# Output norm divided between three engines, first expert set's loads issued between the trunk's, one down product ordered by weight blocks

## The diff under test

Four edits. (1) The loads of the first set's places are no longer issued in one list behind the trunk's last block: extra0 goes behind block 15, extra1 behind block 16, and the others, in a new order, behind block 17. The down blocks of set 0 are loaded in halves, the first halves ("high") as soon as the last but one half product is done. (2) The load of the routing bias goes from GpSimd's start to behind its first two other loads. (3) The down product of set 6 takes the two weight blocks one after the other, and its neighbours (gate-up and the two combines of set 5) stand in another order. (4) The final gain is loaded when set 6's down product is done; GpSimd multiplies the first row half by it, ScalarE scales that by the reciprocal root, VectorE makes only the second row half.

```diff
-FIRST_SET = ["extra0", "extra3", "extra1", 0, "extra2", 1, 2, "hT", 4, 5, "junk", "yg"]
+BEHIND_BLOCK = {NT - 3: ["extra0"], NT - 2: ["extra1"], NT - 1: ["extra3", 0, "extra2", 1, 2, "high", "hT", "rest", "junk", "yg"]}
...
# sync engine
-                def held_set():
-                    for s in FIRST_SET:
+                def held_set(places):
+                    for s in places:
                         if s in ("extra0", "extra1", "extra2", "extra3"):
                             n = int(s[-1])
                             if n == 0:
                                 sp.wait_ge(half_ps, at(half_ps, l, 2 * B_PROJ))
                                 sp.wait_ge(score_ps, at(score_ps, l))
                             elif n == 1:
                                 sp.wait_ge(o_lo_made, at(o_lo_made, l))
...
-                        if s >= 4:
-                            sp.wait_ge(half_ps, at(half_ps, l))
+                        if s == "high" or s == "rest":
+                            sp.wait_ge(half_ps, at(half_ps, l, HALVES - 1 if s == "high" else HALVES))
+                            c = slice(0, BLK // 2) if s == "high" else slice(BLK // 2, BLK)
+                            for n in range(4, 6):
+                                sp.dma_start(ring[:, n, c], stream[l * PER_LAYER + NT + n, :, c]).then_inc(slot_in[n], 16)
+                            continue
...
+                    held_set(BEHIND_BLOCK.get(i, ()))      # in the loop over the trunk's blocks
...
                 def one_set(g, first, last):
                     if first:
-                        held_set()
                         return
...
# GpSimd
-            pool.dma_start(rbias[:], ...).then_inc(rbias_in, 16)
             for l in range(L):
...
                 pool.dma_start(wup[:], a["up"][l]).then_inc(up_in, 16)
                 pool.dma_start(cbias[:].rearrange("p h t -> p (h t)"), a["rel"][l]).then_inc(cb_in, 16)
+                if not l:
+                    pool.dma_start(rbias[:], ...).then_inc(rbias_in, 16)
                 low_part(l, 0)
...
-            pool.wait_ge(down_ps, at(down_ps, L - 1))
+            pool.wait_ge(down_ps, at(down_ps, L - 1, NG - 1))
             pool.dma_start(fgain, a["final_gain"].partition_broadcast(P)).then_inc(fgain_in, 16)
+            pool.wait_ge(fgain_in, at(fgain_in, 0, 1))
+            for half in range(2):
+                c = slice(half * 512, half * 512 + 512)
+                pool.wait_ge(x_added, at(x_added, L - 1, 4 * NG + 2 * half + 1))
+                pool.tensor_tensor(outs[0][:, c], x[:, 0, c], fgain[:, c], ALU.mult).then_inc(gained, 1)
             pool.wait_ge(var_ready, at(var_ready, L, 1))
...
# TensorE
+            def down_by_pairs(l, g):
+                pe.wait_ge(hidT_sb, at(hidT_sb, l, turn_of(g) + 1))
+                pe.wait_ge(yg_sb, at(yg_sb, l, 2 * g))
+                for pair in range(2):
+                    pe.wait_ge(slot_in[4 + pair], at(slot_in[4 + pair], l, g + 2))
+                    w = slot(4 + pair).rearrange("p (e f n) -> p e f n", e=2, f=2)
+                    for half in range(2):
+                        for f in range(2):
+                            for e in range(2):
+                                j = 2 * pair + e
+                                ins = mm(ps[j * SLOTS:(j + 1) * SLOTS, 4 + half, :], hidT[:, f, j * SLOTS:(j + 1) * SLOTS],
+                                         w[:, e, f, half * 512:(half + 1) * 512], f == 0, f == 1)
+                        if pair:
+                            ins.then_inc(down_ps if half else down_half, 1)
...
                 g = NG - 2
                 gate_up(l, g, 0)
+                gate_up(l, g, 1)
                 combine(l, g - 1, 0, 6)
-                gate_up(l, g, 1)
+                gate_up(l, g, 2)
                 combine(l, g - 1, 1, 6)
-                gate_up(l, g, 2)
                 gate_up(l, g, 3)
                 turn_hidden(l, g)
-                down_of(l, g)
+                down_by_pairs(l, g)
...
# ScalarE
                     norm_squares(l)
+                    act.wait_ge(rstd_ready, at(rstd_ready, L, 1))
+                    act.wait_ge(gained, at(gained, 0, 2))
+                    copy(outs[0], outs[0], st[:, 8:9]).then_inc(out_ready[0], 1)
...
# VectorE
-            for tt in range(TT):
-                V.scalar_tensor_tensor(outs[tt], x[:, tt, :], st[:, 8 + tt:9 + tt], fgain,
-                                                    ALU.mult, ALU.mult).then_inc(out_ready, 1)
+            V.scalar_tensor_tensor(outs[1], x[:, 1, :], st[:, 9:10], fgain, ALU.mult, ALU.mult).then_inc(out_ready[1], 1)
```

More of the change, by code:

```diff
@@ L304, in build @@
         cb_in = sig("cb_in", 1, 16)
-        SLOT_LOADS = [TRUNK_IN_SLOT[s] + len(IN_RING) - (s == 3) + 2 * (s == LAST_D_SLOT[0]) if s < 4 else NG - 1
+        SLOT_LOADS = [TRUNK_IN_SLOT[s] + len(IN_RING) - (s == 3) + 2 * (s == LAST_D_SLOT[0]) if s < 4 else NG
                       for s in range(RING)]
@@ L399, in build @@
         late_done = [sig(f"late_done{l}", 0) for l in range(L)]
-        out_ready = sig("out_ready", 0)
+        gained = sig("gained", 0)
+        late_gained = sig("late_gained", 0)
+        out_ready = [sig(f"out_ready{tt}", 0) for tt in range(TT)]
         out_done = sig("out_done", 0, 16)
@@ L636, in held_set @@
                             continue
-                        if s >= 4:
-                            sp.wait_ge(half_ps, at(half_ps, l))
-                        else:
[L640 to L645, removed]
+                        if s == "high" or s == "rest":
[4 more added lines that the diff above has]
+                            continue
@@ new lines, in held_set @@
+                        i = NT - 1 - (NT - 1 - s) % WAYS
+                        sp.wait_ge(lo_made, at(lo_made, l, 2 * i + 2))
+                        sp.dma_start(room_of(ring[:, s, :]), piece_of_set(0, s)).then_inc(slot_in[s], 16)
+                for i in range(0 if l else 1, NT):
+                    s = i % WAYS
+                    if i >= WAYS:
+                        sp.wait_ge(lo_made, at(lo_made, l, 2 * (i - WAYS) + 2))
+                    elif l:
+                        if s == LAST_D_SLOT[0]:
+                            sp.wait_ge(down_half, at(down_half, l - 1))
+                        elif s == LAST_D_SLOT[1]:
+                            sp.wait_ge(down_ps, at(down_ps, l - 1))
+                        else:
+                            sp.wait_ge(gu_ps, at(gu_ps, l - 1, used_up(IN_RING[-1], s)))
+                    n = KC * width(i) if i < B_PROJ else BLK
+                    if i == 0:
+                        sp.dma_start(ring[:, s, 0:c], stream[l * PER_LAYER, :, 0:c]).then_inc(first_in, 16)
+                        sp.dma_start(ring[:, s, c:n], stream[l * PER_LAYER, :, c:n]).then_inc(slot_in[s], 16)
+                        continue
+                    sp.dma_start(ring[:, s, 0:n], stream[l * PER_LAYER + i, :, 0:n]).then_inc(slot_in[s], 16)
+                    if i == HELD_BEHIND:
+                        if l:
+                            sp.wait_ge(gu_ps, at(gu_ps, l - 1, used_up(IN_RING[-1], HELD_SLOT)))
+                        sp.dma_start(slot(HELD_SLOT), stream[l * PER_LAYER + NT + PER_SET + HELD_SLOT]).then_inc(slot_in[HELD_SLOT], 16)
+                    held_set(BEHIND_BLOCK.get(i, ()))
@@ L647, in one_set, with down_pair @@
+                def down_pair(g, b, half):
+                    i = g * PER_SET + (l * PER_LAYER + NT + XG + b)
+                    pair = stream[bass.ds(i, 1)].rearrange("b p (c n) -> p (b c) n", c=4)
+                    return pair[:, :, half * 512:(half + 1) * 512]
                 def one_set(g, first, last):
                     if first:
-                        held_set()
                         return
@@ L682, in _ @@
             for tt in range(TT):
-                sp.wait_ge(out_ready, at(out_ready, 0, tt + 1))
+                sp.wait_ge(out_ready[tt], at(out_ready[tt], 0, 1))
                 sp.dma_start(a["out"][0, tt * P:(tt + 1) * P, :], outs[tt]).then_inc(out_done, 16)
@@ L691, in _ @@
             pool.wait_ge(pool_const, at(pool_const, 0, 1))
-            pool.dma_start(rbias[:], a["rbias"].rearrange("l n -> (l n)").partition_broadcast(P)
-                           .rearrange("p (l n) -> p l n", l=L)).then_inc(rbias_in, 16)
             def low_part(l, n):
@@ L714, in _ @@
                 pool.dma_start(cbias[:].rearrange("p h t -> p (h t)"), a["rel"][l]).then_inc(cb_in, 16)
+                if not l:
+                    pool.dma_start(rbias[:], a["rbias"].rearrange("l n -> (l n)").partition_broadcast(P)
+                                   .rearrange("p (l n) -> p l n", l=L)).then_inc(rbias_in, 16)
                 low_part(l, 0)
@@ L980, in down_of @@
                 for pair in range(2):
-                    pe.wait_ge(slot_in[4 + pair], at(slot_in[4 + pair], l, g + 1))
+                    pe.wait_ge(slot_in[4 + pair], at(slot_in[4 + pair], l, g + 2))
```

(6 more changed lines are left out.)

## The program it belongs to

```python
for l in range(DEPTH):                      # DEPTH = 2
    h = rmsnorm(x, attn_norm_g[l])
    z = h @ w_in[l]                         # 1024 x 6408
    # three token mixers A, B, C from parts of z, with gates g
    mix = g0 * (o_a @ w_proj_a[l]) + g1 * (o_b @ w_proj_b[l]) + g2 * (o_c @ w_proj_c[l])
    x = x + mix @ w_out[l]
    x = x + hier_moe(rmsnorm(x, ffn_norm_g[l]), ...)
return rmsnorm(x, final_norm_g)

def hier_moe(t, ...):                       # 32 experts of width 256, the 2 best of one group of 8
    a = einsum('td,edf->tef', t, w_gate); u = einsum('td,edf->tef', t, w_up)
    hh = silu(a) * u * combine[:, :, None]
    return einsum('tef,efd->td', hh, w_down)
```

## Baseline

| | |
|---|---|
| median of 3 runs | 925.83 us (923.83 to 926.45) |
| the profiled execution, its own time | 924.72 us |
| its span in the trace | 922.9 us |
| PE busy | 818.6 us (89%) |
| ScalarE, VectorE, GpSimd busy | 288.1, 345.1, 341.8 us |
| read from memory | 280.99 MB, 306 GB/s over the span |
| chain that ended last | PE 68%, DMA 18%, DVE 4%, ACT 3%, POOL 3% |

### Its profile

The page is one execution under the profiler, slowest core; times in us unless marked ns, Lnnn a source line. Parts: engine busy times, 40 slices in busy tenths (PEclk is TensorE's granted clock), DMA queues, the critical chain, the costliest instruction groups (busy, mean ns, idle before and its releaser), DMA issues.

```text
span 922.9 us, 11722 instructions
## 1 busy us (share of the span) xinstructions
PE 818.6 (89%) x4882; PEld 561.7 (61%) x4882; DVE 345.1 (37%) x643; ACT 288.1 (31%) x447; POOL 341.8 (37%) x103
## 2 busy tenths in 40 slices
PE   5999999999999968677799999999999998657966
PEld 4899888788864333323279987877888543133312
DVE  2069636515142321112141994553333332121213
ACT  4353655634311000000164355555443001000002
POOL 4888455688600000000078873476873000000000
PEclk9999999999999998899899999999999999888878
DMA  9685222447999999999977622244499999999995
GB/s 341 254 347 184 92 92 92 182 153 311 410 423 428 404 430 427 427 423 413 403 304 294 238 108 92 94 180 148 178 409 418 421 429 413 425 427 428 414 413 191
DMA packets 34793, 282.86 MB, mean 306 GB/s; under 512 B 2592, under 2 KB 2976, under 8 KB 20912
## 3 DMA queue, kind: packets, MB, share of 16 engines
q1 hardware_dynamic: 33984, 277.82, 74.6%
q0 software_dynamic: 752, 4.23, 1.3%
HBM read 280.99 MB, written 1.05 MB: 306 GB/s over the span
## 4 chain that ended last, share of the span: by engine, by line
PE 68%; DMA 18%; DVE 4%; ACT 3%; POOL 3%; issue 2%; SPq 1%; DVEq 0%; POOLq 0%; ACTq 0%
PE ps L750 65%; DMA ring<-in_stream 14%; DMA extra<-in_stream 4%; POOL w_lo L697 3%; DVE gates L1786 1%; PE ps L1203 1%; ACT w_hi L1339 1%; DVE xn L1840 1%; DVE xn L1759 0%; ACT ps L1450 0%; ACT gates L1339 0%; SPq L672 0%; PE ps L815 0%; ACT zkv L1339 0%; PE ps L900 0%
## 5 line engine op out<-in xcount | busy, mean ns | idle before, releaser
L697 POOL TENSOR_TENSOR w_lo<-ring,w_hi 128x2048 fp32r<-128x2048 f32 (+1 forms) x72 | 324.1, 4507 | 134.5 <-ACT w_hi L1339 134.5
L1339 ACT ACTIVATE w_hi<-ring 128x2048 fp32r<-128x2048 f32 (+1 forms) x72 | 134.7, 1871 | 140.1 <-PE ps L750 132.6
L750 PE MATMUL ps<-w_hi,hT_hi 128*128 128x512 f32 (+1 forms) x352 | 116.3, 396 | 2.8 <-ACT w_hi L1339 2.8
L750 PE MATMUL ps<-w_hi,hT_lo 128*128 128x512 f32 (+1 forms) x352 | 111.3, 381 | 0.0
L750 PE MATMUL ps<-w_lo,hT_hi 128*128 128x512 f32 (+1 forms) x352 | 87.9, 381 | 0.9 <-POOL w_lo L697 0.9
L750 PE MATMUL ps<-gates,keysT 128*128 128x512 f32 x128 | 67.2, 655 | 21.5 <-issue 8.7
L1550 ACT ACTIVATE keysT<-ps 128x256 f32<-128x256 f32 x16 | 6.2, 385 | 246.6 <-PE ps L750 246.6
L1981 DVE TENSOR_TENSOR x<-x,ps 128x512 f32<-128x512 f32 x56 | 38.5, 688 | 110.0 <-PE ps L750 109.1
L713 POOL DMA_DIRECT2D wup<-in_up x2 | 1.2, 612 | 206.5 <-PE ps L750 203.8
L750 PEld LDWEIGHTS ps<-w_hi,hT_hi 128*128 128x128 f32 x352 | 66.2, 191 | 16.0 <-ACT w_hi L1339 3.2
L742 POOL DMA_DIRECT2D ring<-in_final_gain x1 | 0.6, 617 | 203.1 <-PE ps L750 203.1
(11 more groups left out here) (240 smaller groups left out, 1176.7 us busy)
## 6 DMA issues: line engine op xcount, KB each, us to landing
ring<-in_stream SPq DMA_DIRECT2D x88, 2048.0 KB, 13.4
extra<-in_stream SPq DMA_DIRECT2D x32, 2048.0 KB, 24.4
ring<-in_stream SPq DMA_DIRECT2D x8, 1024.0 KB, 19.0
ring<-in_stream SPq DMA_DIRECT2D x4, 1552.0 KB, 12.1
ring<-in_stream SPq DMA_DIRECT2D x8, 512.0 KB, 12.3
wup<-in_up POOLq DMA_DIRECT2D x2, 1280.0 KB, 12.1
hT<-in_stream SPq DMA_DIRECT2D x2, 1024.0 KB, 7.6
x<-in_x SPq DMA_DIRECT2D x2, 512.0 KB, 5.4
```

Source lines behind the costliest of these rows:

```text
L697: pool.tensor_tensor(part_of(w_lo, n), raw_half(n), part_of(w_hi, n).bitcast(F32), ALU.subtract).then_inc(lo_made, 1)
L750: return pe.matmul(out, lhsT, rhs, start=start, stop=stop)
L1339: return act.activation(out, in_, ACT.Copy, scale=scale)
```

## Forecast, written ahead of the run

Loads were taken to bound the kernel from the first expert set to a layer's end, once the early sets' products are through. Terms -0.4 -3.5 -0.3 +0.5 = -3.7 us gave 922.1 us, range 920.0 to 925.0.

## Timing with the edit

Run time stayed within half a per cent, down by 0.21%.

| | before | after |
|---|---|---|
| median | 925.81 us (20 runs, 923.83 to 928.92) | 924.18 us (20 runs, 921.35 to 927.42) |
| ratio after / before | | 0.9979 (95% interval 0.9970 to 0.9989) |
| the profiled execution, its own time | 924.72 us | 923.62 us |
| its span | 922.9 us | 921.6 us |
| PE busy | 818.6 us | 821.5 us |

The change is faster by 0.21%, 1.9 us by the ratio. Of that gain its trace, taken from one execution, shows 1.3 us in the span. First the chain of waits of the kernel after, the end of layer 1 (start, us, what), the answer to the chain in the earlier trace rows.

The account below looks back on a forecast made before the run.

Parts of the forecast that it names:

- the interleaved loads bring next to nothing: From the first expert set on: what is sent ahead mostly reappears as a longer dip in the loads; 0.4 us gained.
- the dip near 314 us: In layer 0, 314 to 317 us, the load rate falls to 238 GB/s; the claim was that this dip gets longer.
- the down product by pairs: Set 6's down product: half of the 16 products run inside the 4.06 us wait; 1.8 us less per layer, 3.5 together.
- the last down weights land near 907 us: End of the stream: the last down blocks land near 907 us, only 1 to 2 us before they are needed.
- the output's split: Tail: two output products side by side make the second ready 1.2 us earlier, but the writes queue; 0.3 us gained.
- the routing bias costs 0.5 us: Kernel start: the bias's 0.70 us issue moves in front of GpSimd's first low part, on the chain at 14.46 us; plus 0.5 us.
- the change could end slower: Trunk's last block held up by gate-up loads, VectorE's final additions slowed by GpSimd's gain products: together 927.5 us; slower had chance 0.05.

## Afterwards

### Why the prediction was half right

The forecast was 922.1 us, 3.7 less than before; the measured median is 924.18 us, and the ratio gives 1.9 us less. The range (920.0 to 925.0) held it, but the change lies within 0.3% of the kernel before, where I had given 0.35, and not beyond it, where I had given 0.60.

**The main cause of the result.** Two things decide it. The down product of set 6, made pair by pair of experts (with the new order of its neighbours), gives 4.0 us: alone 922.08 us against 926.40, with an interval of 2.8 to 5.2. In its trace the part of the product behind the landing of the second weight block takes 3.63 us in place of 5.02 in layer 1 and about as much less in layer 0, as it runs at full clock there and no longer in part at half. The load of the final gain, moved forward so that GpSimd can multiply by it, takes part of that back. The traces put it at 1.1 to 1.3 us: TensorE waits 1.07 us in the last down product of the whole change, and 1.24 where the fourth edit was added to the down product alone, for weights that land behind the gain; in the four traces of kernels with the new product and without the gain's load there, this wait is not found (3.75 to 3.82 us for the product, 3.64 being its time before). The measured times point the same way, less sharply: added to the down product alone the fourth edit raises the ratio from 0.9957 to 0.9973, and the gain loaded early lowers that of the whole change from 0.9979 to 0.9953. One run does not bear it out: with the fourth edit taken back the whole change took 0.9975 (0.9957 to 0.9993), no measurable gain, although its trace has no wait.

Step by step:

- *That the interleaved loads bring next to nothing (0.4 us), since the next loads are released by products:* right. Alone they measure 1.0010 (0.9994 to 1.0026), and beside the new down product they change 0.9957 to 0.9953. In layer 0 the lead in bytes is 1.9 MB at most, and a hole of some 3 us at 246 us gives back 1.2 MB; the dip near 314 us, which the prediction expected to widen, stayed about the same.
- *That the down product by pairs saves 1.8 us in each layer, 3.5 in all:* right in size, by luck; 4.0 us measured alone. The lead of layer 0 does come through, as the loads of layer 1 are released by TensorE's products: 1.9 us at the second block's landing there, and 1.39 more behind it. The reason that I gave for the size was wrong. I had half the work left behind the landing, at half the clock, and two errors cancelled: the second pair of experts, whose block lands last, ran at full clock (granted 1.00) and still took 3.63 us for 16 rows, as long as 32 rows take in the other order (3.64). So the order as such saved nothing behind the landing; the saving is the clock's, as the old product had run in part at 0.50 behind a wait of 4.06 us. The sum was off too: 5.02 less 3.64 are 1.4 us in a layer, and I gave no row for the 1.8 that I wrote. The page "TensorE: Matmul & The Clock Gate" of the Trainium skill, section "Part 3: Packing small matmuls — row/col tiling", tells that products in different column groups of the array run at the same time; by that, two experts at a time fill two of four groups, and the trace agrees: 16 rows in two groups take as long as 32 in four.
- *That the last down weights land near 907 us, before they are needed by 1 to 2 us:* this is the step that failed, together with the next. In the whole change they landed at 908.8 us and TensorE waited 1.07 us for them. With the down product alone the wait was no more than 0.15 us (3.79 us for the last product, against 3.64), but of the slack of 1 to 2 us hardly anything was left either. I had put nothing new in front of that landing.
- *That the output's split wins 0.3 us:* the term that was wrong, in sign too. I priced the products running side by side and the two writes behind each other, and there the sign was right (0.14 us won). I did not price the third part of that edit, the load of the gain: 0.5 MB, broadcast to 128 partitions, issued at 901 us, while the last weights were still on their way at 388 GB/s. By size and rate that is 1.35 us in front of the one transfer with no slack left. The page "DMA: Bandwidth & Descriptors" of the Trainium skill, section "SWDGE vs HWDGE vs iDMA", says that a DMA engine goes in turn between the queues that feed it; here the gain, issued by GpSimd, does get through ahead of weights issued before it, and lands after 6.5 us instead of 3.7.
- *That the routing bias costs 0.5 us, as its issue moves onto the chain:* wrong in sign. The issue does cost 0.54 us there, but the first weights were ready 1.17 us earlier (ScalarE's first high part starts at 9.94 instead of 11.11 us), so that the first low part starts 0.49 us earlier. The three kernels traced with the bias late show it (13.89 to 14.00 us), the five with it at the start do not (14.39 to 14.57), and near 200 us the lead is still there (200.21 to 200.37 against 200.73 to 200.93). In measured time it is not shown: the one pair of kernels that differ in the bias alone, both with the new down product and the interleaved loads, took 0.9953 with it at the start and 0.9975 with it late, the other way, with intervals that overlap.
- *That the change could end slower, as the trunk's last block is held up or GpSimd's gain products slow VectorE's additions:* neither was seen. The loads alone cost nothing measurable (1.0010), and from the start of the last combine to the end of the span 11.7 us pass after and 11.9 before.

By these terms the whole would be 4.0 - 0 - 1.2 + 0.1 + 0.5 = 3.4 us, with the gain's load, the split and the bias as the traces have them; 1.9 is measured, with an interval of 1.0 to 2.8. The first term alone is uncertain by 1.2 us either way, and where the rest is lost stays open.

### What to carry to other kernels

When a stage ends with the last bytes of a stream, the slack of the very last transfer caps every gain made ahead of it: read its landing and its first use from the profile, and count both the lead that is won and every byte that an edit puts in front of it. A parameter that is needed only at the end belongs into a stretch where the queue is not full, not in front of the last weights; here that took away a wait of 1.07 us. Loads sent ahead won nothing here, where the following ones are released by products: a hole opened behind them. And a wait can cost more than its own length: ask at which clock the work behind it runs, before half of that work is counted as saved.

### What the runs showed of the hardware

- Two experts' products in turn take as long per block of 16 rows (3.63 us at full clock) as four experts' take for 32 rows (3.64 us). Taking the blocks one after the other halves the rate of these products. Behind the landing of the second block that is no gain at full clock.
- The product behind that landing took 5.0 to 6.4 us in the old order, four times out of four, at a granted clock of 0.50 for part of it and behind 4.1 to 6.1 us without work; in the new order, behind 1.2 us or less without work, it took 3.6 us twelve times out of twelve, at full clock. These 1.4 us in each layer are most of the 3.2 us that the trace of the new product alone gained.
- The granted clock at one and the same place, set 0 of layer 0, was 0.50 for 3 to 10 us between 256 and 268 us in six traces and 1.00 all along in two. Both of these have the interleaved loads, but so have three of the six, so whether the loads have a part in it is open. It moves the products there by about 1.3 us, more than two of the four edits are worth. A difference of that size in a pair of traces is to be looked up in the windows before an edit is credited with it.
- 36 KB of bias at the very start held the second half of x back by 1.4 us (its squares start at 8.24 us with it and at 6.84 without; 8.15 to 8.35 in the five traces with it, 6.64 to 6.84 in the three without), though x itself is 1 MB.
